# A ring of weight chunks refilled by half a place: two transfers of 1 MB a chunk in both expert streams

## Chip, core and metric

The kernel runs on 1 core of one Trainium2 chip. The metric is device time in microseconds, the median of the runs shown.

## What is computed

Two layers of a hybrid diffusion backbone on 256 latent tokens, with 256 context tokens beside them in layer 0. Each layer has a modulated RMSNorm, one input projection, three token mixers (short convolution, neighbourhood attention, windowed attention), a merge and an output projection, and then a mixture of 16 experts. The change lies in the last part:

```python
def expert_choice_ffn(h, w_router, w_gate, w_up, w_down):
    cap = CAPACITY_FACTOR * N // N_EXPERTS          # 32 tokens an expert
    aff = jax.nn.softmax((h @ w_router).astype(jnp.float32), axis=-1)
    gate, idx = lax.top_k(jnp.swapaxes(aff, 1, 2), cap)
    xe = h[bidx, idx]
    a = jnp.einsum('becd,edf->becf', xe, w_gate)    # w_gate, w_up, w_down: 16 x 1024 x 1024, f32
    u = jnp.einsum('becd,edf->becf', xe, w_up)
    ye = jnp.einsum('becf,efd->becd', jax.nn.silu(a) * u, w_down) * gate[..., None]
    return jnp.zeros_like(h).at[bidx, idx].add(ye)
```

Each expert has three matrices of 4 MB, so a layer's experts are 192 MB of weights that are read once.

## The kernel before, in words

**Chunks and places.** A layer's expert weights are cut into `NCH` = 96 chunks of 2 MB (512 rows of a matrix; six chunks an expert, gate, up and down in two each). On chip a chunk lies over 128 partitions, four rows of 1024 floats in each, 16 KB a partition. The chunks go round a set of places: in layer 0 nine places (`ORDER[0]`, L46), all of them one piece: eight of the tile `ring` and the tile `split_slot` (place 8). In layer 1 eleven: the same nine, place 9 (two tiles called `spare`, 1 MB each) and place 10 (`turned_rows` with three of the four rows and a stretch of `CONST` with the last). `slot_pieces` (L1128) gives a place's pieces; chunk c lies in place `ORDER[l][c % NSL[l]]`.

**TensorE.** `product` (L2244) goes through eight blocks of 128 rows, two chunks. Ahead of a chunk's first block it waits until the whole chunk has landed (`expert_in`, L2255). After its last block it signals `chunk_used` (L2261); for a chunk on place 9, also `half_used` after the second (L2263). In layer 0 each expert has 64 chosen tokens (latent and context together), in layer 1 32. An expert pair's rows are gathered and turned between products (L2232, L2241), and results are added back (L2287, L2292).

**SyncE.** It issues all loads of the expert stream, in order, on one queue. The first `NSL[l]` chunks are loaded as places come free in the part ahead (`expert_load`, L1256). Then, at the step `moe` (L1259), for each later chunk it waits until the chunk that had the place is used up (L1261 to L1266) and issues one DMA of 2 MB (L1226); on place 9 it waits for the half and issues 1 MB, then for the whole and issues the other; on place 10 it waits for the whole and issues 1.5 and 0.5 MB. The last two chunks of a layer come row by row, four DMAs of 512 KB each, with a semaphore each (L1217 to L1220), so that TensorE can start on a row. Behind layer 0's stream on the same queue stand layer 1's projection weights (L1235).

**Counts.** DMAs add 16 each to the semaphore of their place, and the value that TensorE waits for is counted from the number of pieces of a place, `slot_count` for the layers ahead (L1137).

Of the kernel before, what the change touches and what calls it, by code (L numbers as in the profile page):

```python
# [30 lines left out]
NE = 16  # L31
# [10 lines left out]
NRING = 8  # L42
# [2 lines left out]
STREAM = [2, 3]  # L45
ORDER = [[2, 3, 6, 7, 4, 5, 8, 0, 1], [9, 7, 4, 10, 3, 6, 0, 5, 8, 1, 2]]  # L46
NSL = [len(o) for o in ORDER]
NCH = 6 * NE
GATE_AT = [0] + [6 * e - 2 for e in range(1, NE)]
UP_AT = [c + 2 for c in GATE_AT]  # L50
# [8 lines left out]
def last_in_slot(l, i):  # L59

    return NCH * l + max(c for c in range(NCH) if c % NSL[l] == i) + 1

# [229 lines left out]
def make_plan():  # L292
# [116 lines left out]
    for l in range(DEPTH):  # L409
# [405 lines left out]
        P.add("route", ns=ns, l=l, early=late, lt=lt, at=at, code=P.tile(dve=True), tile=bias.tile)  # L815
        for c in range(len(early), NSL[l]):
            j = ORDER[l][c]
# [66 lines left out]
def hybrid_dit_kernel(nc, A, out):  # L884
# [7 lines left out]
    with ctx:  # L892
# [143 lines left out]
        def sem(name):  # L1036
            return ctx.enter_context(nc.semaphore(name))
# [80 lines left out]
        expert_in = [sem(f"expert_in{j}") for j in range(max(NSL))]  # L1118
        tail_in = [sem(f"tail_in{j}") for j in range(8)]
        chunk_used = sem("chunk_used")  # L1120
        half_used = sem("half_used")
# [6 lines left out]
        def slot_pieces(l, i):  # L1128

            j = ORDER[l][i]  # L1130
            if j < NRING:
                return [ring[:, SLOT * j:SLOT * j + SLOT].rearrange("p (k n) -> p k n", k=4)]
            if j == NRING + 2:
                return [turned_rows[:], CONST[:, at[1]:at[1] + D].rearrange("p (k n) -> p k n", k=1)]
            return [split_slot[:].rearrange("p (k n) -> p k n", k=4)] if j == NRING else [spare[0][:], spare[1][:]]

        def slot_count(l, i):  # L1137

            pieces = len(slot_pieces(l, i)) if i < NSL[l] else 0
            return 16 * pieces * sum(c % NSL[l] == i for c in range(NCH - 2))  # L1140

        def by_halves(l, c):

            return ORDER[l][c % NSL[l]] == NRING + 1 and c + NSL[l] < NCH - 2

        def expert_row(l, c, k):

# [61 lines left out]
        @block.sync  # L1209
        def _(sp):  # L1210
            sp.dma_start(IDENT, A["consts"][:, 0:128]).then_inc(const_in, 16)

            def load_expert(l, c, halves=None):

                e, part, h = CHUNK[c]
                src = A[("w_exp_gate", "w_exp_up", "w_exp_down")[part]][l, e, 512 * h:512 * h + 512, :].rearrange("(p k) n -> p k n", k=4)
                if c >= NCH - 2:  # L1217
                    for k in range(4):
                        sp.dma_start(expert_row(l, c, k), src[:, k, :]).then_inc(tail_in[4 * (c - NCH + 2) + k], 16)
                    return  # L1220
                pieces = slot_pieces(l, c % NSL[l])
                row = 0
                for i, to in enumerate(pieces):
                    if halves:
                        sp.wait_ge(*halves[i])
                    sp.dma_start(to, src[:, row:row + to.shape[1], :]).then_inc(expert_in[c % NSL[l]], 16)  # L1226
                    row += to.shape[1]

            for l in range(DEPTH + 1):
                for s in P.steps[l]:  # L1230
                    if s.kind == "load":
                        c = s.chunk
                        wait_released(sp, c.before)
                        for at_, shape, ref in c.parts:
                            sp.dma_start(place(c.at + at_, shape), source(ref)).then_inc(w_in[c.n], 16)  # L1235
                        if s.chunk is P.chunks[1]:
                            sp.dma_start(X[:, 0:2, :], A["x"].rearrange("o (t p) d -> p (o t) d", p=128)).then_inc(x_in, 16)
                            sp.dma_start(X[:, 2:4, :], A["ctx"].rearrange("o (t p) d -> p (o t) d", p=128)).then_inc(ctx_in, 16)
                        if s.chunk is P.chunks[11]:
                            sp.dma_start(CONST[:, 128:], A["consts"][:, 128:]).then_inc(late_const_in, 16)  # L1240
                            for l_ in range(DEPTH):
                                sp.dma_start(WR[:, l_, :, :].rearrange("p (h k) e -> p h k e", k=4), A["w_router"][l_].rearrange("(h p k) e -> p h k e", p=128, k=4)).then_inc(late_const_in, 16)
                            sp.dma_start(SINK[:].rearrange("p l h -> p (l h)"),
                                         bcast_rows(A["sw_sink"].rearrange("l h -> (l h)"))).then_inc(late_const_in, 16)
                    elif s.kind == "gt2_bias":
                        sp.wait_ge(pv_ready, s.sets)
                        G = 2 * (s.l + 1)
                        rows, cols = 128 // G, D // G
                        for c in range(G):
                            row = A["b_ada"][s.l, GT2V * D + cols * c:GT2V * D + cols * c + cols]  # L1250
                            sp.dma_start(GT2[s.l][rows * c:rows * c + rows, 0:cols],
                                         bass.AP(tensor=row.tensor, offset=row.offset, ap=[[0, rows]] + list(row.ap))).then_inc(gt2_in, 16)
                    elif s.kind == "router_load":
                        sp.wait_ge(blk_ready, s.c_tile)
                        sp.dma_start(WRN[:], A["w_router"][l].rearrange("(k p) e -> p k e", p=128)).then_inc(wrn_in, 16)
                    elif s.kind == "expert_load":  # L1256
                        wait_released(sp, s.early)
                        load_expert(l, s.d)
                    elif s.kind == "moe":  # L1259
                        for c in range(NSL[l], NCH):  # L1260
                            whole = (chunk_used, NCH * l + c - NSL[l] + 1)  # L1261
                            if by_halves(l, c - NSL[l]):
                                load_expert(l, c, [(half_used, c // NSL[l]), whole])
                            else:
                                sp.wait_ge(*whole)
                                load_expert(l, c)  # L1266
                    elif s.kind == "final":
                        sp.wait_ge(chunk_used, last_in_slot(DEPTH - 1, ORDER[DEPTH - 1].index(1)))
                        sp.dma_start(GF[:], bcast_rows(A["g_final"])).then_inc(gf_in, 16)
                        sp.wait_ge(out_scaled[0], 1)  # L1270
                        sp.dma_start(out[0, 0:128, :], XN[:, 0, :]).then_inc(out_written, 16)
                        sp.wait_ge(out_written, 32)
# [714 lines left out]
        def _(pe):  # L1987
# [23 lines left out]
            for l in range(DEPTH):  # L2011
                first_block = True
                for s in P.steps[l]:
# [66 lines left out]
                    elif kind == "k" and s.blk.out == "nv":  # L2080
                        b = s.blk
                        j, tt = s.k // NTT, s.k % NTT
# [13 lines left out]
                    elif kind == "k":  # L2096
                        b, k = s.blk, s.k
# [22 lines left out]
                    elif kind == "finish":  # L2120
                        b = s.blk
# [87 lines left out]
                    elif kind == "moe":  # L2209
# [34 lines left out]
                        def product(out_bank, stationary, c0, spread, rows=None, between=None):  # L2244

                            for k in range(KD):
                                c = c0 + k // 4
                                if k % 4 == 0 and rows is not None:
                                    pe.wait_ge(xe_ready, xe0 + 2 * rows + k // 4 + 1)
                                if c >= NCH - 2:  # L2250
                                    pe.wait_ge(tail_in[4 * (c - NCH + 2) + k % 4], 16 * (l + 1))
                                elif k % 4 == 0:
                                    i = c % NSL[l]
                                    loads = len(slot_pieces(l, i)) * (c // NSL[l] + 1)
                                    pe.wait_ge(expert_in[i], sum(slot_count(m, i) for m in range(l)) + 16 * loads)  # L2255
                                w = expert_row(l, c, k % 4)
                                for g in range(G):
                                    last = mm(out_bank[tw * g:tw * g + tw, 0:nw], stationary(k), w[:, g::G] if spread else w[:, nw * g:nw * g + nw],  # L2258
                                              start=k == 0, stop=k == KD - 1, tile_position=(0, tw * g))
                                if k % 4 == 3:  # L2260
                                    last.then_inc(chunk_used, 1)  # L2261
                                elif k % 4 == 1 and by_halves(l, c):
                                    last.then_inc(half_used, 1)  # L2263
                                if between:
                                    between(k)
# [124 lines left out]
```

## Time and profile before

| | us |
|---|---|
| median of 3 runs | 1825.1 (1825.01 to 1826.11) |
| the profiled execution | 1824.05 |
| its span | 1822.2 |
| TensorE busy (matmul) | 1681.9, 92% |
| VectorE busy | 760.3, 42% |
| ScalarE busy | 474.9, 26% |
| DMA, mean over the span | 299 GB/s |
| chain that ended last: PE, DMA | 69%, 24% |

The span is that of the profiled execution from its first instruction to its last; its own time holds what lies around it too. The page cuts the span into 40 slices of 45.6 us. Layer 0's experts run from about 583 to 1025 us, layer 1's from about 1379 to 1811 us. In the chain of waits a piece called DMA is the time from a transfer's issue to its landing, with all that is queued ahead of it.

### The profile page before, as it was taken

The page shows a single profiled execution, that of the slowest core. Times are in us where ns is not written, and L with a number is a line of the kernel's source. Part 1 is how long each engine was busy: PE and PEld are TensorE (multiplying, and loading weights), DVE is VectorE, ACT ScalarE, POOL GpSimd, SP SyncE. Part 2 cuts the span into 40 slices and gives each one's busy share as a digit, 9 for nine tenths or more (in the row PEclk, how much of TensorE's full clock was granted, in tenths as well). Part 3 has the DMA queues.
Part 4 walks back from the last instruction along what each step waited for, and adds up shares of the span by engine and source line. Part 5 has one row for each costly group of instructions (what it writes and reads, how often), then busy time and mean ns, then how long its engine had stood idle before and what let it go on. Part 6 is the DMA issues. An engine that isn't in the chain of part 4 may idle for free.

```text
span 1822.2 us, 26444 instructions
## 1 busy us (share of the span) xinstructions
PE 1681.9 (92%) x10822; PEld 972.5 (53%) x10822; DVE 760.3 (42%) x1736; ACT 474.9 (26%) x1044; POOL 108.3 (6%) x151
## 2 busy tenths in 40 slices
PE   6999999999998999999998899999999998787876
PEld 3887777776674333333232398888883332222222
DVE  4455556674434233333323565577753222111111
ACT  4224445552123100000000434466441000000001
POOL 1101210000001000000000022300000000000000
PEclk9999999999999999999999999999999999999988
DMA  9533231127778999999999983185789999999997
GB/s 353 161 92 96 84 102 61 35 82 260 264 280 359 411 427 427 429 427 427 427 428 427 355 264 110 54 242 176 279 330 392 426 427 425 427 427 425 424 428 291
DMA packets 150563, 544.88 MB, mean 299 GB/s; under 512 B 10090, under 2 KB 88368, under 8 KB 125228
## 3 DMA queue, kind: packets, MB, share of 16 engines
q1 hardware_dynamic: 147056, 535.35, 75.0%
q0 software_dynamic: 2976, 7.21, 1.6%
q8 instruction: 87, 1.43, 0.3%
q10 hardware_dynamic: 412, 0.64, 0.1%
q14 instruction: 32, 0.26, 0.0%
HBM read 539.13 MB, written 2.98 MB: 297 GB/s over the span
## 4 chain that ended last, share of the span: by engine, by line
PE 69%; DMA 24%; DVE 3%; ACT 2%; SPq 1%; issue 1%; another core or an unknown queue 0%; POOL 0%; DVEq 0%; ACTq 0%
PE bank L2258 20%; PE bank L2115 11%; PE bank L2116 10%; PE bank L2117 10%; DMA ring<-in_w_exp_down 8%; DMA ring<-in_w_exp_gate 7%; DMA spare<-in_w_exp_up 2%; DMA spare<-in_w_exp_gate 2%; DMA ring<-in_w_exp_up 2%; PE bank L2170 2%; PE bank L2146 2%; PE bank L2005 2%; PE bank L2232 2%; PE bank L2156 2%; PE bank L2287 1%
## 5 line engine op out<-in xcount | busy, mean ns | idle before, releaser
L2258 PE MATMUL bank<-ring,XEP 128*32 128x256 f32 (+1 forms) x2416 | 388.9, 618 | 32.5 <-DMA ring<-in_w_exp_gate 16.3
L2115 PE MATMUL bank<-HT,WH 128*128 128x512 f32 (+1 forms) x800 | 285.9, 357 | 4.0 <-DVE HT L1695 3.2
L2116 PE MATMUL bank<-HT,WH 128*128 128x512 f32 (+1 forms) x800 | 275.3, 344 | 0.0
L2117 PE MATMUL bank<-HT,WL 128*128 128x512 f32 (+1 forms) x800 | 274.8, 343 | 0.0
L2258 PEld LDWEIGHTS bank<-ring,XEP 128*32 128x32 f32 (+1 forms) x2416 | 115.1, 130 | 276.5 <-issue 230.0
L1663 DVE TENSOR_TENSOR WL<-ring,WH 128x1024 fp32r<-128x1024 f32 (+1 forms) x172 | 185.7, 1082 | 140.5 <-ACT WH L1423 139.7
L1927 DVE TENSOR_TENSOR X<-X,bank 128x512 f32<-128x512 f32 x184 | 114.0, 682 | 185.9 <-PE bank L2287 99.9
L1423 ACT CAST WH<-ring 128x1024 fp32r<-128x1024 f32 (+1 forms) x172 | 158.0, 927 | 126.9 <-PE bank L2117 65.9
L2258 PE MATMUL bank<-ring,HIDT 128*32 128x256 f32 (+1 forms) x1200 | 151.8, 485 | 31.2 <-DMA ring<-in_w_exp_down 31.2
L2115 PEld LDWEIGHTS bank<-HT,WH 128*128 128x128 f32 x800 | 151.6, 189 | 47.9 <-issue 25.2
L2117 PEld LDWEIGHTS bank<-HT,WL 128*128 128x128 f32 x800 | 151.8, 190 | 18.5
L2116 PEld LDWEIGHTS bank<-HT,WH 128*128 128x128 f32 x800 | 151.9, 190 | 15.9
L2258 PEld LDWEIGHTS bank<-ring,HIDT 128*32 128x32 f32 (+1 forms) x1200 | 55.6, 125 | 110.0 <-issue 74.3
L1568 ACT ACTIVATE HIDT<-bank 128x512 f32<-128x512 f32 (+1 forms) x32 | 15.7, 490 | 372.1 <-PE bank L2320 372.1
L1962 DVE TENSOR_TENSOR HID<-TH,bank 128x512 f32<-128x512 f32 (+1 forms) x32 | 17.7, 554 | 211.5 <-issue 203.4
L1913 DVE TENSOR_TENSOR YE<-bank,GT 128x512 f32<-128x512 f32 (+1 forms) x32 | 17.9, 558 | 208.4 <-PE bank L2258 208.4
L1562 ACT ACTIVATE TH<-bank 128x512 f32<-128x512 f32 (+1 forms) x32 | 15.7, 490 | 282.8 <-PE bank L2258 282.8
L2115 PE MATMUL bank<-OH,WH 128*128 128x512 f32 (+1 forms) x192 | 67.8, 353 | 1.4 <-ACT GT L1480 0.7
L1347 POOL TENSOR_TENSOR XEP<-XEP,MOD 128x512 f32<-128x512 f32 (+1 forms) x32 | 25.8, 828 | 694.9 <-DVE XEP L1905 694.9
L2116 PE MATMUL bank<-OL,WH 128*128 128x512 f32 (+1 forms) x192 | 64.8, 338 | 0.0
L2117 PE MATMUL bank<-OH,WL 128*128 128x512 f32 (+1 forms) x192 | 64.7, 337 | 0.0
L1314 POOL DMA_DIRECT2D BIAS<-rpb_tiled x64 | 39.4, 621 | 362.4 <-DVE SM L1799 223.6
(253 smaller groups left out, 2034.7 us busy)
## 6 DMA issues: line engine op xcount, KB each, us to landing
ring<-in_w_exp_gate SPq DMA_DIRECT2D x55, 2048.0 KB, 30.7
ring<-in_w_exp_up SPq DMA_DIRECT2D x50, 2048.0 KB, 33.9
ring<-in_w_exp_down SPq DMA_DIRECT2D x47, 2048.0 KB, 36.5
ring<-in_w_ada SPq DMA_DIRECT2D x48, 1024.0 KB, 8.7
ring<-in_w_in SPq DMA_DIRECT2D x40, 1024.0 KB, 8.3
split_slot<-in_w_exp_up SPq DMA_DIRECT2D x8, 2048.0 KB, 28.8
split_slot<-in_w_exp_down SPq DMA_DIRECT2D x8, 2048.0 KB, 33.1
ring<-in_w_in SPq DMA_DIRECT2D x28, 512.0 KB, 5.2
```

What stands on the lines that cost most here:

```text
L1314: pool.dma_start(BIAS[x.at][64 * rr:64 * rr + 64, :].rearrange("p (r k) -> p r k", r=4), toeplitz).then_inc(bias_in[x.bias % 2], 16)
L1423: nc.scalar.copy(natural(WH[b.buffer][:]) if b.out == "nv" else WH[b.buffer][:, 0:b.kk, :], w).then_inc(split_hi, 1)
L1663: nc.vector.tensor_tensor(wl, w, wh.bitcast(f32), ALU.subtract).then_inc(split_lo, 1)
L1927: nc.vector.tensor_tensor(xs, xs, ys, ALU.add).then_inc(x_added, 1)
L2005: last = mm(t[32 * j:32 * j + 32, :], CS[:, 4 * kk + j, :], w[:, j, :], start=kk == 0, stop=kk == 1, tile_position=(0, 32 * j))
L2115: mm(t, wh, hi, start=k == 0, stop=False)
L2116: mm(t, wh, lo, start=False, stop=False)
L2117: last = mm(t, wl, hi, start=False, stop=k == b.kk - 1)
L2146: last = mm(SB_[x.u % 2][:, 0:x.nk], QS[x.p % 2][rows, qp, q0:q0 + 128], k, start=i == 0, stop=i == 2, tile_position=(64 * x.hh, 0))
L2156: last = nc.tensor.transpose(TB[x.u % 2][:, 128 * c:128 * c + 128], PB[x.u % 2][:, 128 * c:128 * c + 128], IDENT)
L2170: last = mm(PVB[64 * hh:64 * hh + 64, 0:SEQ], v, buf[:, hh, c, :], start=c == 0, stop=c == n - 1, tile_position=(0, 64 * hh))
L2258: last = mm(out_bank[tw * g:tw * g + tw, 0:nw], stationary(k), w[:, g::G] if spread else w[:, nw * g:nw * g + nw], start=k == 0, stop=k == ...
```

## The change

Each refill of a place of one piece (0 to 8) is made in two DMAs of 1 MB: rows 0 and 1 of each partition when TensorE has used these two of the chunk before in that place, rows 2 and 3 when it has used the whole. `HALVED` says up to which chunk of a layer; it is 96 for both layers, so it is the other condition that limits it: a chunk whose place would next take one of the last two chunks is handed back whole. The first filling of the places, place 10 and the last two chunks are as before. `halves_used` counts the signals of half chunks over both layers, `load_pieces` and `arrivals` the transfers. TensorE still waits for the whole of a chunk.

```diff
+HALVED = [6 * NE, 6 * NE]
...
-        def slot_count(l, i):
-
-            pieces = len(slot_pieces(l, i)) if i < NSL[l] else 0
-            return 16 * pieces * sum(c % NSL[l] == i for c in range(NCH - 2))
-
         def by_halves(l, c):
 
-            return ORDER[l][c % NSL[l]] == NRING + 1 and c + NSL[l] < NCH - 2
+            j = ORDER[l][c % NSL[l]]
+            return c + NSL[l] < NCH - 2 and (j == NRING + 1 or j <= NRING and c < HALVED[l])
+
+        def halves_used(l, c):
+
+            return sum(by_halves(m, b) for m in range(l + 1) for b in range(c + 1 if m == l else NCH))
+
+        def load_pieces(l, c):
+
+            pieces = slot_pieces(l, c % NSL[l])
+            if len(pieces) == 1 and c >= NSL[l] and by_halves(l, c - NSL[l]):
+                return [pieces[0][:, 0:2, :], pieces[0][:, 2:4, :]]
+            return pieces
+
+        def arrivals(l, i, c_end):
+
+            return 16 * sum(len(load_pieces(l, c)) for c in range(i, c_end, NSL[l])) if i < NSL[l] else 0
...
-                pieces = slot_pieces(l, c % NSL[l])
+                pieces = load_pieces(l, c)
...
                             if by_halves(l, c - NSL[l]):
-                                load_expert(l, c, [(half_used, c // NSL[l]), whole])
+                                load_expert(l, c, [(half_used, halves_used(l, c - NSL[l])), whole])
...
                                     i = c % NSL[l]
-                                    loads = len(slot_pieces(l, i)) * (c // NSL[l] + 1)
-                                    pe.wait_ge(expert_in[i], sum(slot_count(m, i) for m in range(l)) + 16 * loads)
+                                    pe.wait_ge(expert_in[i], sum(arrivals(m, i, NCH - 2) for m in range(l)) + arrivals(l, i, c + 1))
```

## Rows read from the trace of the kernel before

**Rows 1.** The page's slices: GB/s that the DMA engines moved, 45.6 us each.
```profile
GB/s 353 161 92 96 84 102 61 35 82 260 264 280 359 411 427 427 429 427 427 427 428 427 355 264 110 54 242 176 279 330 392 426 427 425 427 427 425 424 428 291
```

**Rows 2.** The chain of waits, end of layer 0: start us, us, what.
```profile
859.35 38.47 DMA ring<-in_w_exp_gate
...
970.42 40.31 DMA ring<-in_w_exp_down
```

**Rows 3.** Timeline of TensorE, layer 0's experts: start us, us, engine line operation [idle before].
```profile
937.36 3.65 PE L2258 MATMUL bank<-split_slot,XEP 128*64 128x512 f32 x16 [0.17 <-DMA split_slot<-in_w_exp_up]
...
1010.78 3.65 PE L2258 MATMUL bank<-ring,HIDT 128*64 128x512 f32 x16 [0.48 <-DMA ring<-in_w_exp_down]
```

**Rows 4.** Stretches: busy us of each engine, granted clock, DMA share, GB/s.
```profile
585.00:595.00 10.00, 10.00 (x50) 3.30 (x46) 1.58 (x5) 1.77 (x3) 0.00 (x0) 1.00 0.85 339
595.00:605.00 10.00, 9.31 (x50) 4.00 (x48) 3.76 (x7) 0.97 (x2) 2.04 (x2) 1.00 0.97 385
605.00:615.00 10.00, 10.00 (x50) 3.41 (x48) 1.58 (x5) 0.60 (x1) 0.00 (x0) 1.00 0.98 388
...
700.00:800.00 100.00, 100.00 (x488) 33.09 (x486) 36.10 (x70) 8.61 (x16) 4.06 (x4) 1.00 1.01 428
1380.00:1390.00 10.00, 10.00 (x84) 3.04 (x80) 0.93 (x3) 0.97 (x2) 0.00 (x0) 1.00 0.93 336
1390.00:1400.00 10.00, 9.53 (x81) 3.35 (x77) 2.19 (x5) 0.76 (x2) 1.19 (x2) 1.00 0.95 373
1400.00:1410.00 10.00, 10.00 (x96) 3.25 (x92) 0.94 (x3) 0.39 (x1) 0.00 (x0) 1.00 1.00 414
1600.00:1700.00 100.00, 79.33 (x728) 27.89 (x724) 16.63 (x36) 4.97 (x12) 1.19 (x2) 0.93 1.01 426
```

**Rows 5.** Timeline of TensorE, layer 1's experts.
```profile
1664.71 3.81 PE L2258 MATMUL bank<-spare,XEP 128*32 128x256 f32 x32 [1.14 <-DMA spare<-in_w_exp_up]
...
1728.57 3.80 PE L2258 MATMUL bank<-ring,XEP 128*32 128x256 f32 x32 [1.09 <-DMA ring<-in_w_exp_up]
...
1738.43 3.39 PE L2258 MATMUL bank<-ring,HIDT 128*32 128x256 f32 x32 [2.51 <-DMA ring<-in_w_exp_down]
```

**Rows 6.** Timeline of TensorE, layer 1's last two chunks.
```profile
1798.50 1.93 PE L2258 MATMUL bank<-ring,HIDT 128*32 128x256 f32 x32 [0.16 <-DMA ring<-in_w_exp_down]
...
1807.55 0.64 PE L2258 MATMUL bank<-ring,HIDT 128*32 128x256 f32 x8 [0.60 <-DMA ring<-in_w_exp_down]
1808.81 0.64 PE L2258 MATMUL bank<-ring,HIDT 128*32 128x256 f32 x8 [0.62 <-DMA ring<-in_w_exp_down]
```

**Rows 7.** Timeline of TensorE, layer 0's first product.
```profile
583.08 7.09 PE L2258 MATMUL bank<-ring,XEP 128*64 128x512 f32 x32 [1.16 <-POOL XEP L1347]
```

**Rows 8.** SyncE's timeline; then, issue by issue from 572.47: KB, us to landing.
```profile
572.47 14.64 SPq L1226 DMA_DIRECT2D ring<-in_w_exp_down  x2
590.21 7.19 SPq L1226 DMA_DIRECT2D ring<-in_w_exp_gate  x2
...
1386.24 5.94 SPq L1226 DMA_DIRECT2D ring<-in_w_exp_up  x2
...
ring<-in_w_exp_down SPq DMA_DIRECT2D x1, 2048.0 KB, 16.2
ring<-in_w_exp_down SPq DMA_DIRECT2D x1, 2048.0 KB, 8.8
ring<-in_w_exp_gate SPq DMA_DIRECT2D x1, 2048.0 KB, 10.3
ring<-in_w_exp_gate SPq DMA_DIRECT2D x1, 2048.0 KB, 9.6
```

**Rows 9.** SyncE's issues by form: ns min/median/max; the page's instruction loads.
```profile
L1226 SPq DMA_DIRECT2D turned_rows<-in_w_exp_gate x2: 4238/4239/4240, 1524.6 to 1580.5; - x2
...
q8 instruction: 87, 1.43, 0.3%
```

## Prediction

> **What bounds the kernel now.** I read the slices of the page first [rows 1]. The DMA rate sits at 427 to 429 GB/s through slices 15 to 22 (layer 0's experts) and at 424 to 428 through slices 32 to 39 (layer 1's). Those are the two expert streams, 192 chunks of 2 MB, and a flat rate is what a full queue looks like. So I ask of each stream whether the DMA engines or TensorE set its end, and where the queue ran dry. The chain of waits answers the first: from 859 us to the end of layer 0 it crosses from a transfer's issue to its landing, 38 to 40 us each time [rows 2], with products of a few us between. Each of these transfers waits for nothing but the ones queued ahead of it. Pace, from TensorE's starts: the split_slot chunk at 937.36 and the chunk at 1010.78 are 15 chunks apart, 73.42 us, 4.895 us a chunk [rows 3]. TensorE's own product of such a chunk is 3.65 us. Before 859 us TensorE is never short of data, but the engines already run at the full rate (428 GB/s from 700 to 800 us), so a microsecond they lose there still arrives at the stream's end. The bound of both streams is thus the moment of the first refill, plus bytes over rate, plus every hole in the queue.
>
> The stretches of 10 us show the holes [rows 4]. Against 428 GB/s, layer 0's start runs at 339, 385 and 388, which is (89 + 43 + 40) x 10 / 428 = 4.0 us lost. Layer 1's runs at 336, 373 and 414: 2.1 us in the first stretch and (55 + 14) x 10 / 428 = 1.6 us in the other two. No other hole stands in the two streams.
>
> **The change, part by part.** It moves the request for the first MB of each refill ahead by half a product; it adds DMAs; it adds signals and waits. TensorE still waits for the whole chunk before it starts one, so nothing is computed sooner.
>
> Counting in the code: a load is split when chunk c + NSL stays below 94, on places 0 to 8. That makes 85 loads of layer 0 (none is split now) and 75 of layer 1, of which the 8 on the spare place are two transfers already: 67. Together 152 transfers more, and the bytes are the same.
>
> *What a transfer more costs in a full queue.* No stream of halves alone is in this trace, so I bound it by the places where a chunk comes in pieces. (a) In layer 1 the chunks that start at 1728.57 and 1738.43 are two apart, and the one between is turned_rows, which comes as 1.5 and 0.5 MB: 9.86 us against 2 x 4.895 = 9.79, so 0.07 us for one more transfer [rows 5]. (b) From the start at 1664.71 to the one at 1738.43 there are 15 chunks with three more transfers: 73.72 against 73.42, 0.10 each, though more instruction loads fall into that stretch. (c) The last two chunks come as eight quarters: 1798.50 to 1808.81 is 10.31 us against 9.79 for two whole ones, 0.52 / 6 = 0.087 each [rows 6]; the last quarter alone, 1808.81 less 1807.55, is 1.26, which would be 5.04 a chunk and (5.04 - 4.895) / 3 = 0.05. So the price lies between 0.04 (rounding (c)'s lower reading down) and 0.10 us. I take 0.08, between (a) and (c), the two cleanest. 152 x 0.08 = **12.2 us**, all of it on the path, as both streams end by their last landing. Ends: 6.1 and 15.2 us.
>
> The Trainium skill has a smaller figure for the same thing: "DMA: Bandwidth & Descriptors", under Bandwidth, Why small descriptors are slow (HBM only), gives a packet a fixed overhead of about 3 cycles inside the engine whatever its size. At the page's 850 MHz and 8 more packets per engine that is an estimate of 0.03 us a transfer, 4.3 us in all, and the sum would then be about +1 instead of the one below.
>
> *What the earlier request gives back.* Layer 0 [rows 7, 8]. The first product is two chunks in 7.09 us from 583.08, so the first place is free at 586.6. Its refill is the second of the two issues that the first SyncE row joins: 572.47 + 14.64 less the 0.33 us of an issue, so 586.78. It lands 8.8 later, at 595.6; the transfer before it landed at 572.47 + 16.2 = 588.7. Spacing 6.9 instead of 4.9: a hole of 2.0. It had been asked for 1.9 before its predecessor landed. The refill at 597.07 (590.21 + 7.19 - 0.33) lands 9.6 later, at 606.7, its predecessor (590.21 + 10.3) at 600.5: a hole of 1.3, asked for 3.4 ahead. So a transfer wants to be asked for some 4.7 us ahead (3.4 + 1.3). With halves the first is asked for 1.8 earlier, 3.7 ahead: the hole shrinks to 1.0. The next hole's chunk is asked for at 595.3, while the queue by then reaches 588.7 + 1.0 + 4 x 2.49 = 599.7: 4.4 ahead, 0.3 left. Gain 3.3 - 1.3 = 2.0 us; bounds: nothing, and all 4.0. Layer 1: its first place is spare and has come back by halves all along, so the 2.1 us of the first stretch stay. The next refills (asked for at 1386.24 and later, right after whole products of 3.8 us) go out 1.9 earlier, which covers the remaining 1.6 us [rows 4, 8]. Bounds: nothing, and 1.6. Together **3.6 us** back, between 0 and 5.6. A request that leaves earlier on the same queue can't delay one behind it, so no loss stands here.
>
> *The rest, at nothing.* SyncE issues 152 DMAs more at 0.33 us [rows 8] and 152 waits; a layer's refills last over 400 us, and behind each of them only the next refill is queued, which waits for a later product anyway. In layer 1 it already sits in the issue for 4.24 us at a time because the queue is full [rows 9]. The 160 waits on the half just stand ahead of waits on the whole. If that cover went, it would be a dry queue, the last rival below. TensorE raises a signal after a chunk's second row: the spare chunk, which has it, takes 3.81 us, a ring chunk, which has not, 3.80 [rows 5]. Instruction loads are 0.3% of the engines' span, and some 300 instructions more on 26,444 are 1% of that [rows 9].
>
> **Sum.** 12.2 - 3.6 = +8.6 us; by layer 85 x 0.08 - 2.0 = +4.8 and 67 x 0.08 - 1.6 = +3.8. The profiled execution took 1824.05 us (span 1822.2), so 1832.7; the median of the runs, 1825.1, is 1.05 above it, which makes **1833.7**. Ends: 6.1 - 5.6 = +0.5 and 15.2 - 0 = +15.2.
>
> **Rivals.**
> *No measurable change.* The price of a transfer is mostly paid in the shadow of the row before it and the low reading holds, 0.04 us: 6.1 - 3.6 = +2.5, 1827.6. For it: the stretch from 700 to 800 us moves 428 GB/s and the one from 1600 to 1700 426, though one chunk in five and a half there comes in two pieces [rows 4]. Against: (b) and (c) are direct, and both above 0.08. The skill's 3-cycle rule, worked out above, also ends in this case; the trace's quarters, 0.087, lean against it so far. Chance 0.15.
> *Faster.* The dry queue at the two starts is all that halves touch: place 2 of the ring (chunk 0 of layer 0) comes free 1.8 us sooner, both holes close entirely, and a transfer more costs nothing since the engines overlap it. Then 5.6 us come back, 1819.5. It decides below a price of (5.6 - 3.65) / 152 = 0.013 us. For it: 2.0 of layer 0's 4.0 us stand in one hole, which an earlier request must shrink. Against: no reading of the price is under 0.04. Chance 0.10.
> *A full queue that counts transfers.* SyncE stands 4.24 us in an issue [rows 9]. If that were a fixed wait at each, halves would be fed at 1 MB per 4.3 us, below the 2.45 at which they land: 3.7 us more for 160 chunks, about 590 us. Against: a landing took 40.3 us from its issue [rows 2], eight chunks deep, while a transfer wants 4.7; even with a dozen places in the queue, halves would leave 29 us of work in it. Chance 0.02.
> *The split isn't felt.* That SyncE asks for the first half no sooner than before holds already wherever the queue is full; it changes only the 3.6 us, and is in the bounds.
>
> **How the numbers follow.** This kernel can be told from no change by about 0.2%, 3.65 us, so slower begins at 1828.8. Forecast 0.73; with the full queue's 0.02 that is 0.75 slower, 0.15 same, 0.10 faster. The range takes both ends of the sum, 1825.6 to 1840.3; left out are the faster case and the full queue.
>
> **What would show it.** Right: the DMA rate in layer 0's stream at 420 to 424 instead of 428; 15 chunks there 1.2 us longer than 73.42; the stretches behind 585 and 1390 us above 339 and 373 GB/s; TensorE's waits for landings in both streams longer, its products as long as before. Wrong: 15 chunks still in 73.4 to 73.7 us would give the price away, a rate above 428 more so; a SyncE that waits for a product while the rate drops would mean the third rival.

## The result, and the profile after

The changed kernel takes 1834.18 us in the median (1832.88 to 1835.43, 4 runs) against 1825.14 (1825.01 to 1826.11, 4 runs): the ratio is 1.0044, with an interval of 1.0032 to 1.0056. It is slower by 5.8 to 10.2 us. The forecast was 1833.7.

The page's slices first, to be read against [rows 1]; the DMA rate of both expert streams has gone down by 1.5%:

```profile
GB/s 353 158 92 95 84 104 58 39 78 266 267 273 387 411 421 420 421 421 421 421 420 420 356 254 122 41 242 184 267 351 402 421 419 421 420 421 421 421 422 278
```

The stretches, as in [rows 4] (busy us of the engines, granted clock, DMA share, GB/s). Layer 1's first product starts 4.5 us later than before, so its stretches lie 4 us later:

```profile
585.00:595.00 10.00, 10.00 (x50) 3.32 (x48) 1.58 (x5) 1.77 (x3) 0.00 (x0) 1.00 0.97 374
595.00:605.00 10.00, 9.31 (x50) 4.06 (x48) 3.76 (x7) 0.97 (x2) 2.04 (x2) 1.00 0.96 369
605.00:615.00 10.00, 10.00 (x48) 3.32 (x46) 1.58 (x5) 0.60 (x1) 0.00 (x0) 1.00 1.01 426
700.00:800.00 100.00, 100.00 (x486) 32.98 (x486) 36.36 (x71) 8.61 (x16) 4.08 (x4) 1.00 1.01 421
1384.00:1394.00 10.00, 10.00 (x84) 3.00 (x80) 0.94 (x3) 0.97 (x2) 0.00 (x0) 1.00 0.88 327
1394.00:1404.00 10.00, 9.53 (x80) 3.34 (x76) 2.19 (x5) 0.76 (x2) 1.19 (x2) 1.00 1.02 430
1404.00:1414.00 10.00, 10.00 (x96) 3.25 (x92) 0.94 (x3) 0.39 (x1) 0.00 (x0) 1.00 1.01 419
```

The two effects of the forecast stand side by side. Layer 0's start is fuller in sum (339, 385, 388 have become 374, 369, 426, so the middle one isn't), and in layer 1 the second stretch is (373 has become 430; the first, 336, has become 327). The long stretch in the middle is slower (428 has become 421) while its DMA share has stayed at 1.01: the engines are as busy and move less.

TensorE's timeline shows where the span's 10.0 us lie. Layer 1's first product in the kernel before:

```profile
1378.72 3.81 PE L2258 MATMUL bank<-spare,XEP 128*32 128x256 f32 x32 [1.21 <-POOL XEP L1347]
```

In the changed kernel the first rows are the first products of the two layers, and the last is the last quarter's product ([rows 6, 7] before):

```profile
583.34 7.09 PE L2269 MATMUL bank<-ring,XEP 128*64 128x512 f32 x32 [1.17 <-POOL XEP L1359]
...
1383.22 3.35 PE L2269 MATMUL bank<-spare,XEP 128*32 128x256 f32 x28 [1.21 <-POOL XEP L1359]
...
1817.94 1.08 PE L2269 MATMUL bank<-ring,HIDT 128*32 128x256 f32 x8 [0.60 <-DMA ring<-in_w_exp_down]
```

From the first product of layer 0 to that of layer 1 it was 1378.72 - 583.08 = 795.64 us in the trace of before, and is 799.88: +4.2. From there to the last quarter's product it was 1808.81 - 1378.72 = 430.09, and is 434.72: +4.6. The rest of the 10.0 is 0.3 ahead of the experts and 0.9 behind the last landing, where the granted clock was 0.51 against 0.58 (0.50 is the lower level, 1.2 GHz of 2.4) and the last product took 1.08 us instead of 0.64. A second trace of the changed kernel has 799.93 and 434.16 us for the two long pieces, so they repeat. Behind the last quarter's start it has 12.8 us where the first has 14.3 and the kernel before 13.4: that last piece differs from run to run and isn't the change's.

### The profile page after: what moved, and what is told of

It reads as the page before. It is cut to its first block, busy times and chain, and to the rows that moved or that the text cites. A ratio compares the mean times of both kernels' runs of the same rounds, so it can differ in the third digit from the quotient of the medians.

```text
span 1832.2 us, 26596 instructions
## 1 busy us (share of the span) xinstructions
PE 1680.3 (92%) x10822; PEld 972.8 (53%) x10822; DVE 760.1 (41%) x1736; ACT 475.0 (26%) x1044; POOL 110.3 (6%) x151
## 4 chain that ended last, share of the span: by engine, by line
PE 65%; DMA 26%; DVE 3%; SPq 2%; ACT 2%; issue 1%; POOL 0%; DVEq 0%; ACTq 0%
PE bank L2269 18%; DMA ring<-in_w_exp_gate 12%; PE bank L2127 11%; PE bank L2128 10%; PE bank L2129 10%; DMA ring<-in_w_exp_down 8%; PE bank L2182 2%; PE bank L2158 2%; PE bank L2168 2%; PE bank L2244 2%; PE bank L2017 2%; DMA split_slot<-in_w_exp_down 2%; DMA CONST<-in_w_exp_gate 2%; DMA spare<-in_w_exp_down 1%; SPq L1238 1%; PE bank L2298 1%
```

## Experiments

The theory under test (A): the loss is the price of 152 transfers more in two streams that run at the DMA engines' rate, and the starts give some of it back. The main rival (B): the loss lies in the hand-back itself, in signals, waits and order. The runs came in three groups, each beside its own runs of the kernel before; times in us from ratios are the ratio less one times 1825.1. One kernel of the ten is the changed one itself, measured again.

### The price without the early request

Both transfers of a refill wait for the whole chunk:

```diff
-                                load_expert(l, c, [(half_used, halves_used(l, c - NSL[l])), whole])
+                                load_expert(l, c, [whole if ORDER[l][c % NSL[l]] <= NRING else (half_used, halves_used(l, c - NSL[l])), whole])
```

> Two transfers of 1 MB a refill as in the changed kernel, but both asked for only when the whole chunk is used up (the spare place as before). Theory A (the time is the price of 152 transfers more, 0.08 us each, less 3.6 us that the earlier request gives back at the two starts): +12.2 us on the kernel before, 1837.3, some 3 us slower than the changed kernel; layer 0's start again at about 339 and 385 GB/s, the stream at 421. Rival B (the cost is in handing back by halves: the signals on TensorE, the waits on SyncE, the order of requests): about 1825 to 1826, and 427 GB/s in the stream.

Measured: 1836.74 against 1826.61, ratio 1.0056 (1.0044 to 1.0068), +10.2 us. The stream ran at 421 GB/s from 700 to 800 us and layer 0's start fell back:

```profile
585.00:595.00 10.00, 9.76 (x46) 3.36 (x48) 3.11 (x9) 1.18 (x2) 1.18 (x2) 1.00 0.71 269
595.00:605.00 10.00, 9.31 (x49) 3.87 (x45) 2.26 (x4) 1.18 (x2) 0.89 (x1) 1.00 1.00 399
605.00:615.00 10.00, 10.00 (x48) 3.53 (x50) 3.09 (x9) 0.97 (x2) 1.15 (x2) 1.00 0.99 371
```

With the early request gone the loss is still there, so rival B falls. (The signals on TensorE are kept in this kernel, but the kernel with one transfer of 8 KB pieces, below, has the loss without them.) That it is 3 us slower than the changed kernel, as expected, isn't shown: +10.2 against +9.0 lies within the intervals.

### The early request almost without the price

```diff
-HALVED = [6 * NE, 6 * NE]
+HALVED = [5, 4]
```

> Halves only for the first 5 chunks of layer 0 and the first 4 of layer 1 (7 transfers more instead of 152). Theory A: 7 x 0.08 - 3.6 = -3.0 us, 1822.1, with the stretches after 585 us as in the changed kernel and 427 GB/s in the streams. Rival (what the start gives is given back later, since TensorE is ahead there and the ring fills again): 1825 to 1826.

Measured: 1823.97 against 1826.61, ratio 0.9988 (0.9980 to 0.9996), -2.2 us. It was measured a second time on another chip:

> The version with halves at the two starts alone once more, to place it against the kernel before: theory A -2 to -3 us as in its first runs; rival: the first result was the chip's spread, 0.

Measured: 1823.34 against 1826.77, ratio 0.9985 (0.9976 to 0.9994), -2.7 us. Both intervals lie below 1. The first trace has the start of the changed kernel (371, 367, 437 GB/s in the three stretches) and the stream of the kernel before (427 from 700 to 800 us):

```profile
585.00:595.00 10.00, 10.00 (x50) 3.38 (x48) 1.90 (x8) 1.59 (x3) 0.00 (x0) 1.00 0.97 371
595.00:605.00 10.00, 9.31 (x48) 3.94 (x46) 3.47 (x6) 1.15 (x3) 2.04 (x2) 1.00 0.95 367
605.00:615.00 10.00, 10.00 (x50) 3.43 (x48) 1.88 (x8) 0.60 (x1) 0.00 (x0) 1.00 1.04 437
700.00:800.00 100.00, 100.00 (x489) 33.35 (x490) 37.00 (x72) 8.33 (x16) 4.08 (x4) 1.00 1.01 427
```

So what the start gives is kept to the end, and this version beats both kernels, by a small step.

### What the price hangs on: the transfer or the pieces in it

A refill in two transfers has twice as many row pieces, of 8 KB instead of 16 KB. Three kernels take the two apart. All are built on the kernel before. The first makes two transfers without more pieces, by cutting at partition 64:

```diff
+                        for p in range(2):
+                            sp.dma_start(to[64 * p:64 * p + 64], src[64 * p:64 * p + 64, row:row + to.shape[1], :]).then_inc(expert_in[c % NSL[l]], 16)
```

> The same 152 transfers more, but a refill is cut by partitions: two transfers of 64 partitions with 16 KB in each, so 1 MB each and as many row pieces as before; both after the whole chunk. Theory A1 (the price is that of a row piece: 8 KB pieces take a little over half of a 16 KB piece, 8 more for each DMA engine): 152 x 0.01 = 1 to 2 us, 1826 to 1827. Rival A2 (the price is that of a transfer, its completion and its start): 12 us, 1837, as with both halves after the whole.

Measured: 2540.05 to 2623.98 in six runs against 1826.61, ratio 1.39 by the two fastest: neither theory had this. The DMA list of 700 to 800 us shows what happened:

```profile
DMA packets 1634, 21.50 MB, mean 215 GB/s; under 512 B 322, under 2 KB 322, under 8 KB 322
...
q1 hardware_dynamic: 1632, 21.46, 100.5%
```

The engines are busy all the time and move half. A 16 KB packet took (1.005 x 16 x 100 us) / 1310 = 1.23 us, against 0.62 before. So the cut at 64 halves the rate of the stream, and the kernel says nothing on the question it was made for. The same cut by alternate partitions does:

```diff
+                            sp.dma_start(to[p::2], src[p::2, row:row + to.shape[1], :]).then_inc(expert_in[c % NSL[l]], 16)
```

> Again 152 transfers more with no more row pieces, both after the whole, but cut by alternate partitions: 64 even, then 64 odd ones, 16 KB in each. Theory A1 (price of a row piece, a transfer itself costs about nothing): +1 to +2 us and 427 GB/s. Rival A2 (price of a transfer): +10 to +12 us. Theory P on the half rate of the cut at partition 64 (the lower and the upper partitions lie behind different paths, and one transfer used only half of them): alternate partitions use all, so no half rate; rival: any transfer of 64 partitions runs at half the rate, 2590 us.

Measured: 1826.97 against 1825.62, ratio 1.0005 (0.9996 to 1.0014): +1.0 us, not told apart from none. 152 transfers more, with as many bytes each as halves have, cost between -0.7 and 2.6 us. The reverse kernel leaves the number of transfers as it was and cuts the pieces. In it the products pair the wrong rows of weights and activations; the work is the same.

```diff
+                        apart = A[("w_exp_gate", "w_exp_up", "w_exp_down")[part]][l, e, 512 * h:512 * h + 512, :].rearrange("(a p b) n -> p a (b n)", a=2, b=2)
+                        sp.dma_start(to.rearrange("p (a b) n -> p a (b n)", a=2), apart).then_inc(expert_in[c % NSL[l]], 16)
```

> The reverse: one transfer of 2 MB a refill, as before, but of 8 KB pieces: each partition takes two rows from either half of the chunk's 512, so the same bytes lie on other partitions, and the experts' products pair the wrong rows. Theory A1 (price of a row piece): 152 x 0.07 = 10.6 us, 1835.7, 422 GB/s. Rival A2 (price of a transfer): 1825, 427 GB/s.

Measured: 1836.91 against 1826.61, ratio 1.0063 (1.0051 to 1.0075), +11.5 us. The whole price is there with one transfer a refill. It is the row pieces (A1), not the transfers (A2). Nor is it where the pieces lie in DRAM: in the changed kernel they start 16 KB apart, here each follows the one before without a gap, and both streams run at 421 GB/s.

### The dose

Four transfers of 512 KB a refill, two at the half and two at the whole:

```diff
-                return [pieces[0][:, 0:2, :], pieces[0][:, 2:4, :]]
+                return [pieces[0][:, r:r + 1, :] for r in range(4)]
```

> The dose: every refill of places 0 to 8 in four transfers of 512 KB, two asked for at the half and two at the whole, so the pieces are 4 KB. Theory A1 (a fixed price a piece): 24 pieces more for an engine and chunk instead of 8, three times 152 x 0.07 = 32 us, less the 3 us of the starts: +29 us; from the means of the 4 KB and 16 KB packets in the trace of before 38 - 3 = +35. DMA rate 407 to 410 GB/s. Rival (halving costs once, what follows is hidden): about +9 to +15.

Measured: 1856.49 against 1826.77, ratio 1.0165 (1.0152 to 1.0179), +30.1 us; 409 GB/s from 700 to 800 us, 411 from 1600 to 1700.

The DMA lists of 700 to 800 us, where the queue never runs dry, put the price on one line. The kernel before, the changed kernel, alternate partitions, one transfer of 8 KB pieces, quarters, in this order (packets, MB, share of 16 engines; the 4-byte packets of the semaphores are those under 512 B):

```profile
DMA packets 2933, 42.76 MB, mean 428 GB/s; under 512 B 323, under 2 KB 323, under 8 KB 323
...
q1 hardware_dynamic: 2928, 42.68, 100.4%
```
```profile
DMA packets 5785, 42.13 MB, mean 421 GB/s; under 512 B 647, under 2 KB 647, under 8 KB 647
...
q1 hardware_dynamic: 5780, 42.05, 101.1%
```
```profile
DMA packets 3265, 42.79 MB, mean 428 GB/s; under 512 B 653, under 2 KB 653, under 8 KB 653
...
q1 hardware_dynamic: 3260, 42.72, 100.5%
```
```profile
DMA packets 5457, 42.10 MB, mean 421 GB/s; under 512 B 321, under 2 KB 321, under 8 KB 321
...
q1 hardware_dynamic: 5453, 42.04, 101.0%
```
```profile
DMA packets 11223, 40.91 MB, mean 409 GB/s; under 512 B 1247, under 2 KB 1247, under 8 KB 11218
...
q1 hardware_dynamic: 11218, 40.85, 102.5%
```

The bytes go with the pieces and not with the transfers: the third, with twice the semaphore packets of the first, moves as much; the fourth, with as few as the first, moves as little as the second. A 2 MB chunk takes 2.097 / 42.76 x 100 = 4.904 us in the first, 4.978 in the second, 5.126 in the last: +0.074 for eight pieces more an engine, +0.222 for twenty-four, three times as much. So a piece more costs an engine 0.074 / 8 = 0.009 us of the stream's time, 9 ns, whether the pieces are of 8 or of 4 KB. The packets' own times grow by a little more: share x 16 x 100 us over the data packets is 0.617 us for 16 KB and 0.315 for 8 KB (1617.6 / 5133), so two of 8 KB take 0.013 us more than one of 16; four of 4 KB (1640 / 9971 = 0.164 each) 0.041 more. That is 13 to 14 ns a piece, but the shares rise too (100.4, 101.1, 102.5%), as if the packets of an engine overlapped a little more, and what reaches the stream's end is the 9 ns.

### Each layer alone

`HALVED = [6 * NE, 0]` and `HALVED = [0, 6 * NE]`, beside the changed kernel on the same chip:

> The changed kernel again, on one chip with the three that follow. With the price as the runs so far show it (the pace of a split stream 0.07 us a chunk slower) 152 x 0.07 - 3.6 = +7 us; by its first measurement +9 us. Both theories need it as their zero.

Measured: 1833.62 against 1825.62, ratio 1.0043 (1.0031 to 1.0056), +7.9 us. Its trace has the same stream, 421 GB/s, but another start in layer 0:

```profile
585.00:595.00 10.00, 10.00 (x48) 3.30 (x46) 1.58 (x5) 1.77 (x3) 0.00 (x0) 1.00 0.85 310
595.00:605.00 10.00, 9.31 (x50) 4.09 (x48) 3.76 (x7) 0.97 (x2) 2.04 (x2) 1.00 0.97 378
605.00:615.00 10.00, 10.00 (x50) 3.32 (x46) 1.58 (x5) 0.60 (x1) 0.00 (x0) 1.00 1.01 427
```

Only the third stretch is fuller than before here (388). So a stretch of 10 us at the start of one trace doesn't give the size of the give-back; the times of the version with halves at the starts alone do.

> Halves in layer 0 only (85 transfers more). Theory A: 85 x 0.07 - 2.0 = +4 us, layer 1 at 426 GB/s as before. Rival B (one layer alone carries the loss, or the loss comes with the queue that stays full over both): 0 or the whole +9.

Measured: 1831.06, ratio 1.0029 (1.0017 to 1.0040), +5.3 us. 421 GB/s in layer 0 (700 to 800 us), 426 in layer 1 (1600 to 1700 us).

> Halves in layer 1 only (67 transfers more). Theory A: 67 x 0.07 - 1.6 = +3 us, or up to +4.5 if layer 1's start gives back nothing, as the traces so far leave open; with the run of layer 0 alone it adds up to the changed kernel's loss. Rival B as there.

Measured: 1828.74, ratio 1.0020 (1.0011 to 1.0029), +3.7 us. 427 and 421 GB/s. The two add up to 9.0 where both together lose 7.9 +- 2.3: each layer pays for its own pieces, and nothing here shows that one acts on the other.

## Why the prediction came out, step by step

**The bound.** Right. Both streams end with their last landing, and a rate lower by 1.5% from 700 us on, where TensorE never waits, arrives at the end of layer 0. TensorE's waits for the stream's transfers grew as it said: its weight loads waited 99.0 us for them instead of 89.3.

**The price of a transfer.** Taken as 0.08 us between 0.04 and 0.10, it measured 0.074: 152 x 0.074 = 11.2 us instead of 12.2. In the timeline, 15 chunks of layer 0 took 1015.46 - 940.87 = 74.59 us, against 73.42 [rows 3]; the text had said 1.2 longer.

```profile
940.87 3.65 PE L2269 MATMUL bank<-split_slot,XEP 128*64 128x512 f32 x16 [0.25 <-DMA split_slot<-in_w_exp_up]
...
1015.46 3.65 PE L2269 MATMUL bank<-ring,HIDT 128*64 128x512 f32 x16 [0.56 <-DMA ring<-in_w_exp_down]
```

The places where a chunk already came in pieces were thus good rows to price it from, though the forecast charged the price to the transfer, and the runs charge it to the pieces. For this change the two are the same number; for another cut they aren't. That the forecast's sum holds although the price stood on the transfer is thus owed to the kind of cut. The low reading of the quarters, 0.05, misled: the quarters in bulk cost 0.222 / 3 = 0.074 like the rest.

**The figure of the Trainium skill.** The Trainium skill's page "DMA: Bandwidth & Descriptors", in Why small descriptors are slow (HBM only), states a fixed overhead a packet of about 3 cycles. The runs agree that a piece has a fixed cost: +0.074 us for eight more, +0.222 for twenty-four. They don't agree on its size: the estimate by 3 cycles was 4.3 us, the runs show 9 ns a piece and 11.2 us, so the measurement decides, and the rival of no measurable change fell with it.

**What the start gives back.** Taken as 3.6 us, probably a little too large. The starts alone gave 2.2 and 2.7 us net of 7 x 0.074 = 0.5, so 2.7 to 3.2; their intervals reach from 1.2 to 4.9, so 3.6 isn't excluded. The sum is then 11.2 - 3.0 = +8.2, inside both intervals of the changed kernel. The price was taken 1.0 too high and the give-back some 0.6, and in the sum these errors work against each other: that the forecast of 1833.7 came within 0.5 us of the median is in part luck. The weak step was "a transfer wants to be asked for some 4.7 us ahead" as one figure for all. SyncE's issues (KB, us to landing) at 573.82, 585.32, 590.47 and 595.62 us of the changed kernel:

```profile
ring<-in_w_exp_down SPq DMA_DIRECT2D x1, 2048.0 KB, 14.9
...
ring<-in_w_exp_down SPq DMA_DIRECT2D x1, 1024.0 KB, 5.9
...
ring<-in_w_exp_gate SPq DMA_DIRECT2D x1, 1024.0 KB, 8.3
ring<-in_w_exp_gate SPq DMA_DIRECT2D x1, 1024.0 KB, 7.6
```

The first half was asked for 3.4 us before its predecessor landed (588.7) and landed 2.5 behind it, at 591.2: no hole, where 1.0 was expected. The half at 595.62 was asked for 3.2 ahead of 598.8 and landed at 603.2, 4.4 behind: a hole of 1.9, where 0.3 was expected. Together 1.9 instead of 1.3, so close in the sum and wrong in both places. The forecast's own first hole didn't fit the figure either: asked for 1.9 ahead and 2.0 late makes 3.9.

**By layer.** +4.8 and +3.8 were forecast; the single-layer runs gave +5.3 (3.1 to 7.3) and +3.7 (2.0 to 5.3).

**What was costed at nothing.** The waits, issues and signals: right as far as alternate partitions show it for the issues (152 more, +1.0 us with an interval that holds 0), and for the signals as far as the loss is the same with them (+10.2, both halves after the whole) and without (+11.5, one transfer of 8 KB pieces). SyncE now stands in a full queue in layer 0 too, 2.1 us at an issue in the median. The wait isn't a fixed one, as the rival of the full queue had it: it was 4.24 us in the kernel before [rows 9], and with quarters it is 1.1. So it goes with the size of a transfer, and halves ran at the same 421 GB/s as one transfer of 8 KB pieces. Where the queue is full the first half goes out later than TensorE frees it, and that costs nothing: with both halves after the whole the stream has the same 421 GB/s. The changed kernel and that with quarters:

```profile
L1238 SPq DMA_DIRECT2D ring<-in_w_exp_gate x102: 327/2123/7352, 503.4 to 1759.8; - x102
...
L1238 SPq DMA_DIRECT2D ring<-in_w_exp_gate x196: 328/1077/3939, 504.3 to 1793.1; - x196
```

**Open.** How much of the give-back belongs to layer 1's start: its second and third stretch are fuller (430 and 419 for 373 and 414), its first isn't (327 for 336), but no run changed that start alone, and a microsecond is about what one run's trace differs from another's.

## What to carry to other kernels

Where the queue is full an earlier request only lets the transfer wait longer in it; it pays where the queue runs dry, so use the finer hand-back for the first few refills and whole ones after that. What a finer transfer cost in this full stream is the number of contiguous pieces that it is cut into, 9 ns each for an engine, and not the number of transfers: cut so that the pieces stay long. Price such a change from the places of the same trace where the finer form already occurs, and over many chunks, as single landings vary by as much as the price: the forecast's reading (c) of the last two chunks, 10.31 us in the kernel before, is 1817.94 - 1808.03 = 9.91 in the changed one, where these chunks are loaded in the same way.

## What the runs showed of the hardware

Transfers over 64 adjacent partitions, 0 to 63 and then 64 to 127, ran at 215 GB/s with all engines busy (a 16 KB packet 1.23 us), those over 64 alternate ones at 428 (0.62 us a packet). The Trainium skill's page "DMA: Bandwidth & Descriptors", Rules for kernel authors, says of two transfers to disjoint partition halves that they serialize and one transfer over all partitions should be used. For the cut at 64 the trace agrees that the halves gain nothing, and shows more than that: halves that only took turns at the full rate would have taken no longer than one transfer. For the alternate cut one transfer over all partitions was no better by more than the interval holds (+1.0 us, -0.7 to 2.6). In The descriptor swizzle the same page of the Trainium skill says that, in a transfer over 128 partitions, partitions 0 to 63 are written through the even ports and 64 to 127 through the odd ones. Half the ports for a transfer would make half the rate. That is argued from the page and from the alternate partitions, and no run here looked at a port.
